# Two held weight tiles in place of three in the stages that end in a norm

## The chip, the cores and the metric

The kernel runs on one core of one Trainium2 chip. The metric is the device time of the program in microseconds (us). All arithmetic is float32 in two parts: each operand is split into a high part (rounded to the matmul format fp32r) and a low part (the remainder), and a product is three matmuls, high x high, high x low, low x high.

## What is computed

One sequence of 512 tokens with 1024 features goes through two transformer blocks. Cut to what matters here:

```python
def first_block(x, ...):
    h = rms_norm(x, attn_norm)
    ...                                  # four mixers, gated and merged
    x = x + merged @ w_merge_out         # stage "wmerge", ends in a norm
    h = rms_norm(x, ffn_norm)
    act = silu(h @ w_gate) * (h @ w_up)
    return x + act @ w_down              # "ffn1", second half "ffn1d1" ends in a norm

def second_block(x, mem, ...):
    h = rmsnorm(x, norm_mix_w)
    x = x + nsa_mixer(h, ...)            # its output projection: stage "nsaO", ends in a norm
    h = rmsnorm(x, norm_cross_w)
    x = x + cross_attention(h, rmsnorm(mem, mem_norm_w))   # keys "ckT", values "cv", output "cao"
    h = rmsnorm(x, norm_ffn_w)
    x = x + ffn(h)                       # "ffn2", second half "ffn2d1"
    return rmsnorm(x, final_norm_w)      # the last norm goes straight to the output
```

## The kernel before

**Weights.** All weights come in one fixed list, `plan`, in tiles of 128 x 1024 numbers (512 KB). SyncE loads them into `ring` (six buffers). ScalarE writes the high part to `w_high` (`split_high`, L333 to L343), GpSimd then writes the low part to `w_low` (`split_low`, L345 to L351); both have three buffers (`SPLIT = 3`), taken in turn. `split_high(a, end)` splits all tiles up to number `end - 1` that are not split yet, and waits for tile n until TensorE has used tile n - 3 (semaphore `w_used`). `tile_for` makes TensorE wait for the low part (`w_lo`). On each engine instructions run in the order in which they are written, so a split that waits holds up all that stands behind it on ScalarE.

**Token stages.** `token_stage` (L537) multiplies activations by a weight of 1024 output columns in two halves of 512 (chunks c = 0 and 1); each of the four token tiles of 128 rows has a PSUM bank for each half. A half of the wmerge, nsaO and cao weights is `per` = 4 weight tiles with two k-steps each; a half of an FFN down projection (11 k-steps) is `per` = 6 tiles, the last with a single k-step and 128 x 512 numbers. A k-step on one token tile is three matmuls of 512 columns (L363, L364, L365 in `product`).

Chunk 0 goes weight tile by weight tile, each over all four token tiles. Chunk 1 of a stage that ends in a norm is done in two parts. Its first `per - held` weight tiles go like chunk 0. The last `held` = 3 ("held" tiles) stay in their buffers, while TensorE goes token tile by token tile through all of them (the per-token part); thus x of token tile 0 is complete early, and its norm can begin while TensorE works on tile 1.

**The norm of a token tile** (`NormTiles`): VectorE adds PSUM to x (L750, `residual_add`), ScalarE squares and sums this half (L406) and takes the root (L423), VectorE inverts it (L431) and scales the tile in two halves (L436); TensorE transposes it in eight blocks (L447, `turn`), ScalarE copies the high part of the transposed tile into `hT` (L460, `high_part`), VectorE writes the low part into `hL` (L466, `low_part`). TensorE does the transposes of tile t - 1 behind the products of tile t, VectorE does the low parts of tile t - 1 behind the scale of tile t, and ScalarE does the high parts of tile t - 1 behind the root of tile t. The transposes of the last tile stand at the stage's end; for nsaO they stand behind the second tile of the next stage, ckT (`last_norm_turn`). In the last stage, ffn2d1, nothing is transposed: the scaled tiles are stored.

**nsaO** does one thing more: between chunk 1's first part and the per-token part TensorE transposes the normalized memory (L481), and ScalarE and VectorE copy it into `memT` and `memL` (L526, L532), which ckT needs. On ScalarE this stands ahead of the next split.

**Next stages.** After wmerge and cao comes an FFN, whose first products need `hT`, `hL` of all tokens (512 columns). After nsaO comes ckT, 8 weight tiles of the cross-attention keys over 256 memory columns (`feature_stage`). After ffn1d1 all engines meet in a block in which GpSimd clears the semaphores of the stages (`clear_stage`), and then the sparse attention's projections start.

Of the kernel before, what the change touches and what calls it, by code (L numbers as in the profile page):

```python
# [63 lines left out]
SPLIT = 3  # L64

PLAIN = 2


C_ID = 0
# [98 lines left out]
def build(nc, w, out):  # L168

    ctx = ExitStack()  # L170
    with ctx:
        def sb(name, shape, scope=ctx, dt=F32):
            return scope.enter_context(nc.sbuf_tensor(name, list(shape), dt))
# [62 lines left out]
        def weight_plan():  # L236
# [10 lines left out]
            for f0 in range(0, NF, FG):  # L247
                for f in range(f0, f0 + FG):
                    if f >= PLAIN:
                        seven_at.append(len(plan))  # L250
# [23 lines left out]
            for f0 in range(0, NF, FG):  # L274
                for f in range(f0, f0 + FG):
                    if f >= PLAIN:
                        seven_at.append(len(plan))
# [34 lines left out]
        def tile_view(buf, n, depth):  # L312
            _, _, k, width = plan[n]
            at_ = n % RING if depth == RING else place_of[n]
            return buf[:, at_, 0:k * width].rearrange("p (k c) -> p k c", c=width)

        def wait_loaded(eng, n):
            eng.wait_ge(w_ready[n % RING], 16 * (n // RING + 1))
# [14 lines left out]
        def split_high(a, end):  # L333

            while state["high"] < min(end, len(plan)):
                n = state["high"]
                wait_loaded(a, n)
                if n in freed:
                    a.wait_ge(u_used, freed[n])
                elif n >= SPLIT:  # L340
                    a.wait_ge(w_used, n - SPLIT + 1)
                nc.scalar.activation(tile_view(w_high, n, SPLIT), tile_view(ring, n, RING), ACT.Copy).then_inc(w_hi, 1)  # L342
                state["high"] += 1  # L343
# [10 lines left out]
        def tile_for(pe, n, name):  # L354

            assert plan[n][0] == name, (plan[n][0], name, n)
            pe.wait_ge(w_lo, plain_no[n] + 1)
            return tile_view(w_high, n, SPLIT), tile_view(w_low, n, SPLIT)

        def product(ps, stationary, moving, first, last):  # L360

            (sh, sl), (mh, ml_) = stationary, moving
            nc.tensor.matmul(ps, lhsT=sh, rhs=mh, start=first, stop=False)  # L363
            nc.tensor.matmul(ps, lhsT=sh, rhs=ml_, start=False, stop=False)  # L364
            return nc.tensor.matmul(ps, lhsT=sl, rhs=mh, start=False, stop=last)  # L365
# [171 lines left out]
        def token_stage(block, name, actT, kt, chunks, evac, engines, tiles=NT, norm_gain=None, norm_dst=None,  # L537
# [9 lines left out]
            slots, n = [], state["used"]  # L547
            for wname, width in chunks:
                per = -(-kt // (1024 // width))
                slots.append((n, per, width, wname))  # L550
                n += per
            with ExitStack() as sc:
                out_v, out_a, chain, tile_done = (sem(f"{name}_{k}", sc) for k in ("outv", "outa", "chain", "tile"))
                norm = NormTiles(f"{name}n", sc, x, norm_gain, norm_dst, True,
                                 banks[len(chunks) % 2], *norm_bufs) if norm_gain is not None else None
                store = norm is not None and norm_dst is None

                @block.tensor
                def _(pe):
                    for c, (n0, per, width, wname) in enumerate(slots):  # L560
                        if c >= 2:
                            by_v = sum(n_v[:c - 1])
                            by_a = tiles * (c - 1) - by_v
                            if by_v:
                                pe.wait_ge(out_v, by_v)
                            if by_a:
                                pe.wait_ge(out_a, by_a)

                        def products(s, kk, wh, wl, t):
                            k = s * (1024 // width) + kk  # L570
                            tok_ = slice(t * P, (t + 1) * P)
                            if k == 0 and c < 2:
                                vacant(pe, c * tiles + t)
                            if c == 0 and t == 0:
                                ready(pe, k)
                            return product(bank[banks[c % 2][t]][:, 0:width], (actT[0][:, place[k], tok_], actT[1][:, place[k], tok_]),
                                           (wh[:, kk, :], wl[:, kk, :]), k == 0, k == kt - 1)

                        held = min(SPLIT, per) if norm is not None and c == len(slots) - 1 else 0
                        for s in range(per - held):  # L580
                            wh, wl = tile_for(pe, n0 + s, wname)
                            for kk in range(plan[n0 + s][2]):
                                for t in range(tiles):
                                    mm = products(s, kk, wh, wl, t)
                                if kk == plan[n0 + s][2] - 1:
                                    mm.then_inc(w_used, 1)
                                if c == 0:
                                    behind(pe, s * (1024 // width) + kk)
                        if held and between is not None:
                            pe.wait_ge(out_v, tiles)  # L590
                            between["pe"](pe)
                        for t in range(tiles if held else 0):
                            for s in range(per - held, per):
                                wh, wl = tile_for(pe, n0 + s, wname)
                                for kk in range(plan[n0 + s][2]):
                                    mm = products(s, kk, wh, wl, t)
                                if t == tiles - 1:
                                    mm.then_inc(w_used, 1)
                            if t < tiles - 1:
                                mm.then_inc(tile_done, 1)  # L600
                            if t >= 1 and not store:
                                if t == 1:
                                    pe.wait_ge(out_v, tiles)
                                    if between is not None:
                                        between["turn"](pe)
                                norm.turn(pe, t - 1)
                        if held and not store and last_turn:
                            norm.turn(pe, tiles - 1)
# [36 lines left out]
                @block.scalar  # L645
                def _(a):
                    if sum(n_v) < tiles * len(chunks):
                        empty(a, False)
                    if norm is not None:
                        (n0, per, width, _) = slots[-1]  # L650
                        split_high(a, n0 + SPLIT)
                        for t in range(tiles):
                            a.wait_ge(out_v, t + 1)
                            norm.square(a, t, 0, BANK)
                        if between is not None:
                            between["a"](a)
                        split_high(a, n0 + per)
                        for t in range(tiles):
                            a.wait_ge(out_v, tiles + t + 1)
                            norm.square(a, t, BANK, BANK)  # L660
                            norm.root(a, t)
                            if t >= 1 and not store:
                                norm.high_part(a, t - 1)
                            if t == tiles - 2:
                                split_high(a, n0 + per - min(SPLIT, per) + SPLIT + 1)
                        split_high(a, n0 + per - min(SPLIT, per) + SPLIT + 2)
                        if not store:
                            norm.high_part(a, tiles - 1)
                    if ahead is not None:
                        split_high(a, n)  # L670
                        ahead["high"](a)
                    else:
                        split_high(a, n + SPLIT)
# [1059 lines left out]
        def ffn_stage(block, name, gate_w, up_w, actT, bufs, taps, f0, plain, r0, sets, act_bank, ready, vacant, spare_free):  # L1733
# [13 lines left out]
            def lifts(r):  # L1747

                ahead_ = FG - PLAIN
                return r + 1 - (r > ahead_) - (r > ahead_ + 2 * FG - PLAIN)  # L1750

# [257 lines left out]
        def ffn(block, name, gate_w, up_w, down_w, taps, norm_gain, norm_dst, normed_before, r0):  # L2009

            with ExitStack() as sc:
# [12 lines left out]
                g = sb(f"{name}_g", [P, 2, S + 2], sc) if taps is not None else None  # L2024
                r1 = r0 + FG - PLAIN
                seven = Seven(sums, lambda r: 7 if r < r1 else 6 if r > r1 else None)
# [3 lines left out]

                low, acted = ffn_stage(block, f"{name}u0", gate_w, up_w, actT, bufs, taps, 0, PLAIN, r0, ((0, 1, 2), (3, 4, 5)), 6,
                                       Normed(normed_before), None, lambda a: a.wait_ge(normed_before.low, 2 * NT))
# [91 lines left out]
        n0 = state["used"]  # L2124
# [847 lines left out]
```

## Time and profile before

| | us |
|---|---|
| time, median of 3 runs (1845.04 to 1845.82) | 1845.63 |
| the profiled execution: its own time | 1847.51 |
| its span in the profile | 1845.7 |
| TensorE (PE) busy | 1772.8 (96%) |
| VectorE (DVE), ScalarE (ACT), GpSimd (POOL) busy | 941.2, 825.5, 954.7 |
| mean granted TensorE clock, share of full | 0.98 |

The profile's timeline gives for each group of instructions the start and the duration in us, the engine, the line of the kernel (L12 is line 12), the operation, what it writes and reads, and in brackets how long the engine had been idle before and which instruction ended that. Matmul ends are modelled; the starts are records. What matters for the time is idle time of TensorE and what ends last at a stage's boundary, since an engine that is busy half the time can still be late at one place.

### The profile page before, as it was taken

How to read it: one execution, taken by the hardware profiler on the slowest of the kernel's cores; microseconds unless marked ns; L12 is line 12 of the kernel's file. 1: busy time of each engine (PE TensorE's matmuls, PEld its weight loads, DVE VectorE, ACT ScalarE, POOL GpSimd, SP SyncE). 2: the span in 40 equal slices, each digit the busy share in tenths (PEclk: the TensorE clock that was granted, in tenths of full speed). 3: DMA queues.
4: the chain of work that ended last, by engine and by line, in shares of the span. 5: the costliest groups of instructions: out<-in, count | busy, mean ns of one | idle time of the engine just before them, and what ended most of it. 6: DMA issues, size and time to landing. Idle time of an engine off the chain costs nothing. (4 is left out here: it accounts for less than half of the span.)

```text
span 1845.7 us, 27645 instructions
## 1 busy us (share of the span) xinstructions
PE 1772.8 (96%) x10494; PEld 1551.0 (84%) x10494; DVE 941.2 (51%) x1590; ACT 825.5 (45%) x1649; POOL 954.7 (52%) x697
## 2 busy tenths in 40 slices
PE   6999999999998999999979999999899989999998
PEld 4998777778887998899868988888788779989996
DVE  2444233345446772475048337995323288717842
ACT  4223434323334652455236327885434356515643
POOL 2453322224443775577436417994463247747862
PEclk8999999999999999999989988999999989999999
DMA  6232121113352223233324312011251223333341
GB/s 226 80 92 58 44 60 41 55 44 97 89 182 80 87 97 115 80 115 109 120 66 127 114 34 69 2 36 58 92 160 60 78 69 92 109 109 92 93 137 46
DMA packets 222900, 162.15 MB, mean 88 GB/s; under 512 B 9768, under 2 KB 197296, under 8 KB 222768
## 3 DMA queue, kind: packets, MB, share of 16 engines
q1 hardware_dynamic: 221712, 159.32, 28.1%
q8 instruction: 84, 1.38, 0.3%
q10 hardware_dynamic: 1056, 1.06, 0.2%
q14 instruction: 48, 0.39, 0.1%
HBM read 156.15 MB, written 2.11 MB: 86 GB/s over the span
## 5 line engine op out<-in xcount | busy, mean ns | idle before, releaser
L350 POOL TENSOR_TENSOR w_low<-ring,w_high 128x1024 fp32r<-128x1024 f32 (+2 forms) x223 | 484.2, 2175 | 639.5 <-ACT w_high L342 639.3
L363 PE MATMUL psum<-hT,w_high 128*128 128x512 f32 (+1 forms) x1072 | 378.2, 353 | 9.9 <-PEq L185 6.4
L342 ACT ACTIVATE w_high<-ring 128x1024 fp32r<-128x1024 f32 (+2 forms) x223 | 212.2, 955 | 383.4 <-PE psum L365 383.4
L364 PE MATMUL psum<-hL,w_high 128*128 128x512 f32 (+1 forms) x1072 | 371.0, 346 | 0.0
L365 PE MATMUL psum<-hT,w_low 128*128 128x512 f32 (+1 forms) x1072 | 370.7, 346 | 0.0
L363 PEld LDWEIGHTS psum<-hT,w_high 128*128 128x128 f32 x1072 | 206.7, 193 | 38.3 <-issue 11.8
L365 PEld LDWEIGHTS psum<-hT,w_low 128*128 128x128 f32 x1072 | 206.1, 192 | 24.9
L364 PEld LDWEIGHTS psum<-hL,w_high 128*128 128x128 f32 x1072 | 206.8, 193 | 21.6
L1711 POOL TENSOR_TENSOR w_low<-ffn_sums,w_high 128x512 fp32r<-128x512 f32 x120 | 169.3, 1425 | 50.4 <-ACT w_high L1706 50.0
L1711 POOL TENSOR_TENSOR w_low<-ring,w_high 128x512 fp32r<-128x512 f32 x120 | 155.4, 1298 | 60.8 <-ACT w_high L1706 54.3
L363 PE MATMUL psum<-ffn_th,w_high 128*128 128x256 f32 x640 | 181.6, 284 | 5.0 <-DVE ffn_g L1945 3.4
L365 PE MATMUL psum<-ffn_th,w_low 128*128 128x256 f32 x640 | 181.4, 283 | 0.0
L364 PE MATMUL psum<-ffn_tl,w_high 128*128 128x256 f32 x640 | 181.3, 283 | 0.0
L750 DVE TENSOR_TENSOR x<-x,psum 128x512 f32<-128x512 f32 x56 | 36.0, 683 | 232.2 <-PE psum L365 232.2
L363 PE MATMUL psum<-w_high,ffn_act 128*128 128x512 f32 x352 | 137.2, 390 | 0.0
L364 PE MATMUL psum<-w_low,ffn_act 128*128 128x512 f32 x352 | 137.0, 389 | 0.0
L365 PE MATMUL psum<-w_high,ffn_act 128*128 128x512 f32 x352 | 136.9, 389 | 0.0
L363 PEld LDWEIGHTS psum<-ffn_th,w_high 128*128 128x128 f32 x640 | 123.0, 192 | 5.6 <-DVE ffn_g L1945 3.8
L365 PEld LDWEIGHTS psum<-ffn_th,w_low 128*128 128x128 f32 x640 | 123.1, 192 | 0.0
L364 PEld LDWEIGHTS psum<-ffn_tl,w_high 128*128 128x128 f32 x640 | 123.0, 192 | 0.0
L363 PE MATMUL psum<-w_high,hT 128*128 128x256 f32 (+2 forms) x320 | 106.4, 333 | 3.6 <-POOL w_low L350 2.9
L1706 ACT ACTIVATE w_high<-ring 128x512 fp32r<-128x512 f32 x120 | 75.2, 630 | 73.0 <-PE psum L365 72.9
(418 smaller groups left out, 3766.1 us busy)
## 6 DMA issues: line engine op xcount, KB each, us to landing
ring<-in_w_in SPq DMA_DIRECT2D x58, 512.0 KB, 3.4
ring<-in_ffn_w_up SPq DMA_DIRECT2D x44, 512.0 KB, 3.7
ring<-in_w_gate SPq DMA_DIRECT2D x22, 512.0 KB, 3.7
ring<-in_w_up SPq DMA_DIRECT2D x22, 512.0 KB, 4.7
ring<-in_w_down SPq DMA_DIRECT2D x20, 512.0 KB, 3.7
ring<-in_ffn_w_down SPq DMA_DIRECT2D x20, 512.0 KB, 3.8
ring<-in_nsa_w_in SPq DMA_DIRECT2D x18, 512.0 KB, 3.5
ring<-in_ca_wkv SPq DMA_DIRECT2D x16, 512.0 KB, 3.6
```

Source lines behind the costliest of these rows:

```text
L342: nc.scalar.activation(tile_view(w_high, n, SPLIT), tile_view(ring, n, RING), ACT.Copy).then_inc(w_hi, 1)
L350: nc.gpsimd.tensor_tensor(tile_view(w_low, n, SPLIT), tile_view(ring, n, RING), tile_view(w_high, n, SPLIT), ALU.subtract).then_inc(w_lo, 1)
L363: nc.tensor.matmul(ps, lhsT=sh, rhs=mh, start=first, stop=False)
L364: nc.tensor.matmul(ps, lhsT=sh, rhs=ml_, start=False, stop=False)
L365: return nc.tensor.matmul(ps, lhsT=sl, rhs=mh, start=False, stop=last)
L750: return nc.vector.tensor_tensor(dst, dst, ps, ALU.add)
L1706: nc.scalar.activation(operand_place(w_high, r, j), self.source(r, name), ACT.Copy).then_inc(u_high, 1)
L1711: nc.gpsimd.tensor_tensor(operand_place(w_low, r, j), self.source(r, name), operand_place(w_high, r, j), ALU.subtract).then_inc(u_low, 1)
```

## The change

A new constant `HELD = 2` sets how many weight tiles the per-token part keeps. In chunk 1 of the five stages wmerge, ffn1d1, nsaO, cao and ffn2d1 one more weight tile is multiplied over all token tiles ahead of the per-token part, and ScalarE's three splits of the next stage's first tiles stand earlier: the first ahead of the per-token part, the second behind token tile 2, the third behind the last token tile's root, ahead of its high parts. Each split's condition (tile n - 3 used) is the same.

```diff
 PLAIN = 2
+
+HELD = 2
...
-                        held = min(SPLIT, per) if norm is not None and c == len(slots) - 1 else 0
+                        held = HELD if norm is not None and c == len(slots) - 1 else 0
                         for s in range(per - held):
...
                         if between is not None:
                             between["a"](a)
-                        split_high(a, n0 + per)
+
+                        split_high(a, n0 + per - HELD + SPLIT)
                         for t in range(tiles):
                             a.wait_ge(out_v, tiles + t + 1)
                             norm.square(a, t, BANK, BANK)
...
                             if t == tiles - 2:
-                                split_high(a, n0 + per - min(SPLIT, per) + SPLIT + 1)
-                        split_high(a, n0 + per - min(SPLIT, per) + SPLIT + 2)
+                                split_high(a, n0 + per - HELD + SPLIT + 1)
+                        split_high(a, n0 + per - HELD + SPLIT + 2)
                         if not store:
                             norm.high_part(a, tiles - 1)
```

On TensorE the 24 matmuls of the third tile from the end (two k-steps, four token tiles) now stand ahead of the per-token part, and each token tile is followed by its predecessor's eight transposes after 12 matmuls in place of 18 (in ffn1d1 9 in place of 15). In nsaO the 16 transposes of the memory stand behind those 24 matmuls too. VectorE, GpSimd and SyncE have the same instructions in the same order.

ScalarE in wmerge, from the four squares of chunk 0 to the copies of the second token tile's high parts (L342 splits, L406 squares, L423 roots, L460 high parts), before:

```order
L406 ACTIVATE wnorm_h,stat<-x 128x512 x4
L342 ACTIVATE w_high<-ring 128x1024
L406 ACTIVATE wnorm_h,stat<-x 128x512
L423 ACT_TABLE_LOAD
L423 ACTIVATE stat<-stat 128x1
```

After (lines of the changed kernel, L344 is the split):

```order
L408 ACTIVATE wnorm_h,stat<-x 128x512 x4
L344 ACTIVATE w_high<-ring 128x1024 x2
L408 ACTIVATE wnorm_h,stat<-x 128x512
L425 ACT_TABLE_LOAD
L425 ACTIVATE stat<-stat 128x1
```

The first split of the next stage's weights has come to stand beside the last own one, ahead of the first token tile's square.

ScalarE at the end of nsaO and the start of ckT (L370 copies of ckT's products), before:

```order
L406 ACTIVATE cross_h,stat<-x 128x512
L423 ACTIVATE stat<-stat 128x1
L460 ACTIVATE hT<-psum 128x4x128 x2
L342 ACTIVATE w_high<-ring 128x1024
L460 ACTIVATE hT<-psum 128x4x128 x2
L342 ACTIVATE w_high<-ring 128x1024
L718 UNCONDITIONAL_BRANCH
L370 ACTIVATE ckT_15219<-psum 128x256
```

After:

```order
L408 ACTIVATE cross_h,stat<-x 128x512
L425 ACTIVATE stat<-stat 128x1
L462 ACTIVATE hT<-psum 128x4x128 x2
L344 ACTIVATE w_high<-ring 128x1024
L462 ACTIVATE hT<-psum 128x4x128 x2
L721 UNCONDITIONAL_BRANCH
L372 ACTIVATE ckT_15213<-psum 128x256
```

The split behind the last token tile's high parts is gone from there; what stands ahead of them is now the split of ckT's third tile, no longer its second.

## Rows read from the trace of the kernel before

**Rows 1.** The page: busy us, share of the span, instructions.

```profile
PE 1772.8 (96%) x10494; PEld 1551.0 (84%) x10494; DVE 941.2 (51%) x1590; ACT 825.5 (45%) x1649; POOL 954.7 (52%) x697
```

**Rows 2.** Timeline of TensorE, wmerge: start us, us, engine line [idle before].

```profile
556.47 0.39 PE L363 MATMUL psum<-w_high,mT 128*128 128x512 f32 x1
...
557.15 0.39 PE L363 MATMUL psum<-w_high,mT 128*128 128x512 f32 x1
...
561.68 0.50 PE L363 MATMUL psum<-w_high,mT 128*128 128x512 f32 x1 [0.97 <-POOL w_low L350]
...
567.62 1.23 PE L447 MATMUL psum<-const,wnorm_h 128*128 128x128 f32 x8 [0.21 <-DVE wnorm_h L436]
...
572.79 1.03 PE L447 MATMUL psum<-const,wnorm_h 128*128 128x128 f32 x8
...
577.76 1.03 PE L447 MATMUL psum<-const,wnorm_h 128*128 128x128 f32 x8
...
580.77 1.32 PE L447 MATMUL psum<-const,wnorm_h 128*128 128x128 f32 x8 [1.97 <-DVE wnorm_h L436]
...
583.82 0.79 PE L363 MATMUL psum<-hT,w_high 128*128 128x512 f32 x1 [1.74 <-DVE hL L466]
```

**Rows 3.** Timeline of VectorE and ScalarE, wmerge's per-token part.

```profile
563.37 0.69 DVE L750 TENSOR_TENSOR x<-x,psum 128x512 f32<-128x512 f32 x1 [6.58 <-PE psum L365]
...
564.83 1.28 ACT L423 ACT_TABLE_LOAD   x1
...
568.05 0.68 DVE L750 TENSOR_TENSOR x<-x,psum 128x512 f32<-128x512 f32 x1
...
577.96 0.69 DVE L750 TENSOR_TENSOR x<-x,psum 128x512 f32<-128x512 f32 x1 [0.36 <-PE psum L365]
```

**Rows 4.** Timeline of VectorE, ffn1d1: adds of token tiles 0, 2 and 3.

```profile
920.35 0.69 DVE L750 TENSOR_TENSOR x<-x,psum 128x512 f32<-128x512 f32 x1 [15.52 <-PE psum L365]
...
929.56 0.68 DVE L750 TENSOR_TENSOR x<-x,psum 128x512 f32<-128x512 f32 x1
...
934.08 0.68 DVE L750 TENSOR_TENSOR x<-x,psum 128x512 f32<-128x512 f32 x1
```

**Rows 5.** Timeline of VectorE, ffn2d1: first and last add.

```profile
1827.92 0.69 DVE L750 TENSOR_TENSOR x<-x,psum 128x512 f32<-128x512 f32 x1 [15.52 <-PE psum L365]
...
1839.26 0.68 DVE L750 TENSOR_TENSOR x<-x,psum 128x512 f32<-128x512 f32 x1
```

**Rows 6.** Timeline of all engines, end of ffn1d1.

```profile
936.70 1.06 ACT L342 ACTIVATE w_high<-ring 128x1024 fp32r<-128x1024 f32 x1
...
937.84 4.66 POOL L350 TENSOR_TENSOR w_low<-ring,w_high 128x1024 fp32r<-128x1024 f32 x2 [2.15 <-ACT w_high L342]
...
944.60 0.77 PE L363 MATMUL psum<-hT,w_high 128*128 128x512 f32 x1 [6.40 <-PEq L185]
```

**Rows 7.** Timeline of TensorE and of VectorE's first add, nsaO and ckT.

```profile
1287.08 1.91 PE L481 MATMUL psum<-const,mem 128*128 128x128 f32 x16
...
1293.27 0.50 PE L363 MATMUL psum<-w_high,hT 128*128 128x512 f32 x1 [1.55 <-POOL w_low L350]
...
1294.96 0.69 DVE L750 TENSOR_TENSOR x<-x,psum 128x512 f32<-128x512 f32 x1 [4.08 <-PE psum L365]
...
1310.33 0.36 PE L363 MATMUL psum<-memT,w_high 128*128 128x256 f32 x1 [0.50 <-POOL w_low L350]
...
1315.27 0.36 PE L363 MATMUL psum<-memT,w_high 128*128 128x256 f32 x1 [1.84 <-POOL w_low L350]
...
1323.45 0.36 PE L363 MATMUL psum<-memT,w_high 128*128 128x256 f32 x1 [4.20 <-POOL w_low L350]
```

**Rows 8.** Windows view: stretch, us, busy (instructions), granted clock, DMA share, GB/s.

```profile
584.00:590.00 6.00, 6.00 (x21) 4.79 (x22) 6.00 (x4) 0.00 (x0) 3.40 (x2) 0.75 0.54 154
...
1324.00:1328.00 4.00, 4.00 (x23) 4.00 (x22) 0.00 (x0) 0.00 (x0) 3.99 (x2) 0.57 0.65 215
1328.00:1334.00 6.00, 6.00 (x52) 6.00 (x51) 0.85 (x2) 2.82 (x5) 4.03 (x2) 1.00 0.48 162
```

## The prediction, before the changed kernel was run

> **What bounds the kernel now.** I read the page's shares first [rows 1]: TensorE is busy 96% of the span, so only places where TensorE stands still, or where the program ends behind another engine, can change the time much. The median of the runs is 1845.63 us; the profiled execution's own time is 1847.51 us with a span of 1845.7, so I add my sum to the span and carry the same sum to the median.
>
> Next I looked only where the change acts: the last half-width chunk of the five token stages that end in a norm (wmerge, ffn1d1, nsaO, cao, ffn2d1). The PE timeline of wmerge [rows 2] shows the rate first: three products of 512 columns start 0.68 us apart in all, so one is 0.227 us, 24 of them (one weight tile over four token tiles) are 5.44, 18 are 4.08 and 12 are 2.72. It then shows 0.97 us of waiting for the low part of the last weight tile, and at the end two stalls: 1.97 us before the last eight transposes and 1.74 before the next stage's first product, neither of which waits for weights.
>
> The rows of VectorE and ScalarE in the same stretch [rows 3] show a chain. For a token tile VectorE adds the product to x, waits for ScalarE's square and root, then scales; the next add stands behind the scale and behind the low parts of the tile before. The second add follows the first after 4.68 us, of which 1.28 are the load of ScalarE's table, in the first tile alone. In ffn1d1, where TensorE has only 15 products per token tile, the adds come every 4.52 us [rows 4]: that is the chain at its own pace. In wmerge TensorE needs 577.76 - 572.79 = 5.0 per tile (18 products and 0.9 for eight transposes), so there TensorE sets the pace and the chain has 0.4 us to spare in each tile.
>
> **Part 1, two held tiles in place of three.** The products are the same and so is their number. 24 of them move ahead of the per-token part, and each token tile keeps 12 behind it (9 in the two down projections, whose last weight tile has one k-step). Work between the start of the old held part and the first finished token tile goes from 18 products to 24 + 12, or from 15 to 24 + 9: 18 more in all five stages, 4.08 us. TensorE then needs only 2.72 + 0.9 = 3.6 us per tile (2.0 to 2.9 in the down projections) against 4.52 in the chain, so VectorE's chain takes over everywhere. It starts later and ends later; TensorE's lead over it is of no use to anybody.
>
> wmerge: the wait of 0.97 goes (the split starts at the same moment, and its consumer comes 24 - 6 products later), and with it about 0.2 for restarting (the product after the wait is shown with 0.50, the others with 0.39). First add: +4.08 - 0.97 - 0.24 = +2.9. From first to last add before: 577.96 - 563.37 = 14.59; after, by the chain, 4.68 + 2 x 4.52 = 13.72. Last add: +2.9 - 0.9 = **+2.0**. From the last add to the next stage's first product (583.82 - 577.96 = 5.86) nothing changes: it is one token tile's own scale, transposes, high and low parts.
>
> cao: the same rows recur (wait 0.97, adds 14.59 apart, 6.0 to the next stage), so **+2.0**.
>
> ffn2d1, the end of the program [rows 5]: there is no weight wait, and the last add follows the first after 11.34 us, the chain's own pace without transposes, already now. The whole chain moves by 4.08, and the program ends behind it: **+4.1**.
>
> ffn1d1: the last add moves by +4.1 as well (934.08 - 920.35 = 13.73 is already chain). What ends last here is another thing, which brings the second part in.
>
> **Part 2, the next stage's first weights.** Of the next stage's three tiles one is split (ScalarE, 1.06, then GpSimd, 2.4) before the per-token part, one behind the third token tile, one behind the last, ahead of the last high parts; before, it was none, one, one, one, the last of them behind the last high parts. No instruction is added. The early one costs nothing: ScalarE has done its squares and waits for the first add. Where the next stage is an FFN (wmerge, cao) it gains nothing either, since that stage's first product waits for hL [rows 2], and its first tile alone lasts 5.44 us.
>
> At ffn1d1's end [rows 6] it gains. All engines meet there to clear the stage's semaphores; the last to come is GpSimd, which ends its second split at 942.50, and TensorE starts at 944.60, 2.10 later. After the change only one split is left behind the last add: ScalarE at add + 2.62 (936.70 - 934.08), GpSimd 1.14 later for 2.4, so add + 6.15; with the add at 938.2 that is 944.3, and TensorE starts at 946.4. The shift of 4.1 shrinks to **+1.8**.
>
> nsaO, followed by ckT, is the one stage with a net gain [rows 7]. In it a split of the last own tile stands behind the copies of the memory's transposes (1287.08), and the product that needs it starts 6.19 later (1293.27). That chain moves by 5.44 as a whole: the transposes come after both early tiles, TensorE waits 2.9 us in place of 1.55, first add +5.4. No table is loaded here, so the second add follows after 4.68 - 1.28 = 3.4 us, the others after 4.6 and 4.52: first at 1300.4, third at 1308.4, last at 1312.9. The third tile's transposes start 2.8 behind its add (580.77 - 577.96) and take 1.0, so they end at 1312.3; before, they ended at 1309.8 (1310.33 less the wait). Now the waits: ckT's first three tiles waited 0.50, 1.84 and 4.20 us for their low parts, the last because its split stood behind the high parts of the last token tile, whose transposes TensorE runs only after ckT's second tile. That knot is undone. A ckT tile takes 24 products of some 0.12 (52 were counted in 6 us at full clock [rows 8]), 2.88, so two end at 1318.1, the transposes at 1319.1, and the third tile's low part (last add + 6.15) is there at 1319.1: third tile at 1319.2 where it started at 1323.45. The fourth now waits about 1.5 for its split, which still stands behind the high parts, and starts at 1323.6. Before, the third tile lost 4 x 0.43 = 1.7 us to a lower clock [rows 8], so the fourth started at about 1328.0. Gain: **-4.4**, taken because no long idle stretch of TensorE stands ahead of that tile any more; -2.8 if the half-speed stretch stays.
>
> **Sum.** 2.0 + 2.0 + 4.1 + 1.8 - 4.4 = +5.5 us: 1851.2 for the span, 1851.1 for the median.
>
> **A rule against the rows.** The largest waits of TensorE in these stages are those for weights: 0.97 twice, 1.55, 0.50, 1.84 and 4.20, together 10.0 us. If they were simply to go, and nothing else moved, the time would be 1835.6; for that the norm chain would have to fit behind TensorE's 3.6 us, and it is 4.52 wherever nothing else slows it [rows 4]. The Trainium skill, "Perfetto Trace Analysis", section Optimization Strategy, advises just this: find the gaps of the engine that counts, see what they wait for, and let that start sooner. By that rule alone the change is a gain of 10 us; by the rows only ckT gets one.
>
> **The clock.** The granted clock was 0.75 in the 6 us after wmerge's end, and 0.57 in four us of ckT after TensorE had waited 4.20, then 1.00 [rows 8]. The two levels are 1.2 and 2.4 GHz; the first of these stretches lost about 6 x 0.25 = 1.5 us. After the change TensorE idles more inside the per-token parts (1.6 us before wmerge's first transposes, 2.2 before ffn1d1's, 2.9 in nsaO) and longer before the last transposes (about 3.3 against 1.97). I cost this at nothing net: the slow stretches at stage starts exist already, and those inside the per-token part fall where TensorE has slack. The bounds are one such stretch less or more at three stage starts, plus or minus 4.5. The Trainium skill, "TensorE: Matmul & The Clock Gate", section Why this matters for your kernels, says that idle gaps between bursts of products drop the clock in mid-kernel; the rows agree, and it speaks against this change.
>
> **Rivals.**
> 1. The chain hides and the weight waits go: 1835.6. Against it stand the adds 4.52 apart. 3%. With a part of it (clock stretches vanish at the stage starts, ckT gains more, about -5 against the sum) the time is 1841 to 1842: another 3%.
> 2. The losses are halved: the slow stretches at two or three stage starts shrink by 1 to 1.5 us each, since their place against the restart shifts: 1847 to 1849. 17%.
> 3. Slower still, one mechanism: the 2.9 us wait in nsaO and the gaps of 1.6 and 2.2 us at the first transposes drop the clock within the per-token part. Twelve products at half speed take 5.4 us, more than the chain's 4.52, so TensorE sets the pace again. It decides once such a stretch covers more than 4 products per tile; a stretch costs up to 1.5, in three or four stages +4: 1855. 14%.
> 4. The forecast, +5.5 give or take 2: 63%.
>
> A measurement tells about 0.2% (3.7 us) from no change, that is 1849.3. Slower by more: the forecast, nearly all, with rival 3: 76%. Within 0.2%: 18%. Faster by more: 6%. The range from 1847.5 to 1855.5 takes in rival 2 from 1847.5 up, rival 3, and the clock's bounds.
>
> **What would show it.** VectorE's adds 4.5 to 4.7 us apart in wmerge, nsaO and cao with no wait for TensorE before them; no TensorE wait for weights in wmerge and cao, some 2.9 in nsaO; ckT's third tile without the 4.20; ScalarE's split ahead of the last high parts; the distance from the last add to the program's end unchanged. Adds 5 us apart, or a third ckT tile that still waits 4 us, would refute me; so would a clock of 0.5 within the per-token part.

## The result, and the profile after

| | before | after |
|---|---|---|
| time, median of 8 runs each (us) | 1845.41 (1843.98 to 1847.32) | 1851.91 (1846.97 to 1853.26) |
| ratio after / before | | 1.0028, 95% interval 1.0017 to 1.0040 |
| profiled execution: own time, span | 1847.51, 1845.7 | 1851.4, 1849.6 |

The change makes the kernel slower by 0.28%, some 5.2 us (3.1 to 7.4); the ratio goes by the means, and the medians lie 6.5 us apart. 1851.1 was forecast for the median.

The eight executions of the kernel before differ by 3.3 us among themselves, those of the changed one by 6.3, which is as much as the effect. So I read the trace stage by stage: how much later an event is than its twin of before, and how much of that arises within the stage. Lines of the changed kernel are 2 or 3 higher: L753 is the add, L449 the transposes, L365 the first of three products, L344 and L352 the splits.

TensorE in wmerge, timeline after (answers to [rows 2]):

```profile
570.11 1.23 PE L449 MATMUL psum<-const,wnorm_h 128*128 128x128 f32 x8 [1.57 <-DVE wnorm_h L438]
...
573.92 1.03 PE L449 MATMUL psum<-const,wnorm_h 128*128 128x128 f32 x8
...
577.86 1.32 PE L449 MATMUL psum<-const,wnorm_h 128*128 128x128 f32 x8 [0.18 <-DVE wnorm_h L438]
582.38 1.61 PE L449 MATMUL psum<-const,wnorm_h 128*128 128x128 f32 x8 [3.20 <-DVE wnorm_h L438]
585.44 0.79 PE L365 MATMUL psum<-hT,w_high 128*128 128x512 f32 x1 [1.44 <-DVE hL L468]
```

VectorE's adds in the same stage (answers to [rows 3]):

```profile
565.86 0.69 DVE L753 TENSOR_TENSOR x<-x,psum 128x512 f32<-128x512 f32 x1 [9.40 <-PE psum L367]
...
570.54 0.68 DVE L753 TENSOR_TENSOR x<-x,psum 128x512 f32<-128x512 f32 x1
...
575.07 0.68 DVE L753 TENSOR_TENSOR x<-x,psum 128x512 f32<-128x512 f32 x1
...
579.59 0.68 DVE L753 TENSOR_TENSOR x<-x,psum 128x512 f32<-128x512 f32 x1
```

The wait for weights (0.97) is gone. In its place TensorE waits 1.57 us for the first scaled tile and 3.20, not 1.97, for the last. The adds come 4.68, 4.53 and 4.52 us apart, and only the first still waits for TensorE: VectorE had been idle 9.40 us before it, where it was 6.58. The chain has become the bound, as forecast: from the first add to the last it takes 13.73 us (13.72 forecast).

The end of ffn1d1, all engines (answers to [rows 4] and [rows 6]; the first row is the last add):

```profile
940.47 0.68 DVE L753 TENSOR_TENSOR x<-x,psum 128x512 f32<-128x512 f32 x1
...
943.09 1.06 ACT L344 ACTIVATE w_high<-ring 128x1024 fp32r<-128x1024 f32 x1
...
944.22 2.36 POOL L352 TENSOR_TENSOR w_low<-ring,w_high 128x1024 fp32r<-128x1024 f32 x1 [2.17 <-ACT w_high L344]
...
948.69 0.77 PE L365 MATMUL psum<-hT,w_high 128*128 128x512 f32 x1 [3.46 <-PEq L187]
```

One split of GpSimd stands behind the last add, not two, and ends 6.11 us after it; TensorE starts 2.11 later.

TensorE in nsaO and ckT, with VectorE's first add (answers to [rows 7]):

```profile
1295.36 1.91 PE L483 MATMUL psum<-const,mem 128*128 128x128 f32 x16
...
1301.54 0.50 PE L365 MATMUL psum<-w_high,hT 128*128 128x512 f32 x1 [2.90 <-POOL w_low L352]
...
1303.23 0.69 DVE L753 TENSOR_TENSOR x<-x,psum 128x512 f32<-128x512 f32 x1 [4.07 <-PE psum L367]
...
1320.86 1.03 PE L449 MATMUL psum<-const,cross_h 128*128 128x128 f32 x8
...
1326.40 0.35 PE L365 MATMUL psum<-memT,w_high 128*128 128x256 f32 x1 [1.33 <-POOL w_low L352]
```

The wait in nsaO grew from 1.55 to 2.90 (2.9 forecast). ckT's waits of 0.50, 1.84 and 4.20 are gone; one of 1.33 is left, ahead of its fourth tile (1.5 forecast).

The last stage, VectorE's first and last add (answers to [rows 5]):

```profile
1831.84 0.69 DVE L753 TENSOR_TENSOR x<-x,psum 128x512 f32<-128x512 f32 x1 [19.60 <-PE psum L367]
...
1843.17 0.68 DVE L753 TENSOR_TENSOR x<-x,psum 128x512 f32<-128x512 f32 x1
```

VectorE is idle 19.60 us ahead of the first add, where it was 15.52: 4.08 more, which is 18 products. The adds span 11.33 us, before 11.34, and the program ends 6.4 us behind the last add in both.

Stage by stage, in the two profiled executions. A stage starts at VectorE's adds of chunk 0; the stretch of nsaO ends at ScalarE's copy of ckT's fourth tile, and the last stage at its last add:

| stretch | how late at its start | at its end | arises in it | forecast |
|---|---|---|---|---|
| wmerge, to the next stage's first product | -0.33 | +1.62 | +1.95 | +2.0 |
| ffn1 | +1.62 | +2.31 | +0.69 | 0 |
| ffn1d1, to the first product behind it | +2.31 | +4.09 | +1.78 | +1.8 |
| sparse attention | +4.09 | +2.84 | -1.25 | 0 |
| nsaO and ckT's start | +2.84 | -1.41 | -4.25 | -4.4 |
| rest of the cross attention | -1.41 | -1.40 | 0.0 | 0 |
| cao | -1.40 | +0.72 | +2.12 | +2.0 |
| ffn2 | +0.72 | -0.17 | -0.89 | 0 |
| ffn2d1 | -0.17 | +3.92 | +4.09 | +4.1 |

The edited stages give 5.69 us against a forecast of 5.5. The unedited stretches gave 1.45 back in this pair of executions, and wmerge began 0.33 early, which leaves the span's 3.9.

### The profile page after: what moved, and what is told of

It is laid out like the page before. It is cut to its first block and busy times, and to the rows that moved or that the text cites. A ratio compares the mean times of both kernels' runs of the same rounds, so it can differ in the third digit from the quotient of the medians.

```text
span 1849.6 us, 27645 instructions
## 1 busy us (share of the span) xinstructions
PE 1774.0 (96%) x10494; PEld 1550.7 (84%) x10494; DVE 935.6 (51%) x1590; ACT 825.6 (45%) x1649; POOL 953.3 (52%) x697
## 3 DMA queue, kind: packets, MB, share of 16 engines
q1 hardware_dynamic: 221712, 159.32, 28.4%
HBM read 156.15 MB, written 2.11 MB: 86 GB/s over the span
## 5 line engine op out<-in xcount | busy, mean ns | idle before, releaser
L352 POOL TENSOR_TENSOR w_low<-ring,w_high 128x1024 fp32r<-128x1024 f32 (+2 forms) x223 | 482.0, 2165 | 642.6 <-ACT w_high L344 642.5
L344 ACT ACTIVATE w_high<-ring 128x1024 fp32r<-128x1024 f32 (+2 forms) x223 | 212.1, 955 | 397.8 <-PE psum L367 397.8
L365 PE MATMUL psum<-hT,w_high 128*128 128x512 f32 (+1 forms) x1072 | 377.4, 352 | 6.6 <-PEq L187 3.5
L365 PEld LDWEIGHTS psum<-hT,w_high 128*128 128x128 f32 x1072 | 206.3, 192 | 35.3 <-issue 9.0
L365 PE MATMUL psum<-ffn_th,w_high 128*128 128x256 f32 x640 | 181.7, 284 | 4.5 <-DVE ffn_g L1948 3.0
L753 DVE TENSOR_TENSOR x<-x,psum 128x512 f32<-128x512 f32 x56 | 35.9, 680 | 241.5 <-PE psum L367 241.5
L365 PE MATMUL psum<-w_high,ffn_act 128*128 128x512 f32 x352 | 137.7, 391 | 0.0
L365 PEld LDWEIGHTS psum<-ffn_th,w_high 128*128 128x128 f32 x640 | 123.0, 192 | 5.2 <-DVE ffn_g L1948 3.4
L365 PE MATMUL psum<-w_high,hT 128*128 128x256 f32 (+2 forms) x320 | 107.1, 335 | 4.9 <-POOL w_low L352 4.2
```

The lines of the kernel that those rows point to most:

```text
L352: nc.gpsimd.tensor_tensor(tile_view(w_low, n, SPLIT), tile_view(ring, n, RING), tile_view(w_high, n, SPLIT), ALU.subtract).then_inc(w_lo, 1)
L753: return nc.vector.tensor_tensor(dst, dst, ps, ALU.add)
```

## Experiments

The theories: A, VectorE's norm chain starts 18 products later and sets the end of each stage, and only ckT gives something back; B, the loss is a lower TensorE clock behind the longer idle stretches; C, the loss comes from the split that stands ahead of the per-token part. Diffs are against the changed kernel. In each the kernel before ran on the same chip; in the first group its median was 1847.43, in the second 1846.30, so ratios are what to compare.

### Two held tiles in nsaO alone

```diff
-HELD = 2
+HELD = {'nsaO': 2}
...
-                        held = HELD if norm is not None and c == len(slots) - 1 else 0
+                        held = HELD.get(name, SPLIT) if norm is not None and c == len(slots) - 1 else 0
```

(and `HELD.get(name, SPLIT)` in the three splits)

> Two held tiles in nsaO alone, three in the four other stages. Theory A (VectorE's norm chain starts 18 products later and sets the stage's end; only ckT gives something back): every loss is gone and the gain of 4.4 us at ckT is left, so 4.3 us under the kernel before, about 1841; ckT's third tile no longer waits 4.2 us. Theory B (the loss is a lower TensorE clock behind longer idle stretches, not the chain): nsaO has the longest new wait, 2.9 us, so this kernel keeps a good part of the loss, within 2 us of the kernel before or slower. Theory C (the loss is the extra split on ScalarE and GpSimd ahead of the per-token part): nsaO loses as the others do, no gain.

Measured: 1840.82 us, ratio 0.9971 (0.9961 to 0.9980), 5.4 us less than before. TensorE, timeline:

```profile
1297.64 0.50 PE L365 MATMUL psum<-w_high,hT 128*128 128x512 f32 x1 [2.90 <-POOL w_low L352]
...
1322.51 0.35 PE L365 MATMUL psum<-memT,w_high 128*128 128x256 f32 x1 [1.33 <-POOL w_low L352]
```

The same two waits as in the changed kernel, and a gain. B had to put a loss here, behind the longest new wait, and C too; neither holds for this stage.

### Two held tiles in the last stage alone

```diff
-HELD = 2
+HELD = {'ffn2d1': 2}
```

> Two held tiles in ffn2d1 alone, the last stage, behind which no matmul and no split stand. Theory A: first and last add 4.1 us later, the program 4.1 us longer than the kernel before, about 1849.5, adds still 4.7, 3.3 and 3.3 apart. Theory B: TensorE's clock has nothing left to slow, 0. Theory C: this stage splits nothing for a next one, 0.

Measured: 1849.97 us, ratio 1.0019 (1.0010 to 1.0029), 3.5 us more (1.8 to 5.4). VectorE's first and last add:

```profile
1831.88 0.69 DVE L753 TENSOR_TENSOR x<-x,psum 128x512 f32<-128x512 f32 x1 [19.60 <-PE psum L367]
...
1843.22 0.68 DVE L753 TENSOR_TENSOR x<-x,psum 128x512 f32<-128x512 f32 x1
```

Both are 3.96 later than in [rows 5], and the idle time ahead of the first is again 19.60. This stage splits nothing for another and no matmul follows, so B and C both gave 0. A stands.

### Two held tiles, the splits where they were

```diff
-                        split_high(a, n0 + per - HELD + SPLIT)
+                        split_high(a, n0 + per)
...
-                                split_high(a, n0 + per - HELD + SPLIT + 1)
-                        split_high(a, n0 + per - HELD + SPLIT + 2)
+                                split_high(a, n0 + per + 1)
+                        split_high(a, n0 + per + 2)
```

> Two held tiles in all five stages, but ScalarE's splits of the next stage's tiles stand where they stood in the kernel before (one behind token tile 2, one behind the last, one behind its high parts). Theory A: wmerge, cao and ffn2d1 lose the same 2.0, 2.0 and 4.1 us, ffn1d1 the whole 4.1 (GpSimd again ends two splits behind the last add), nsaO with ckT about 3.9 in place of a gain of 4.3: 16 us over the kernel before, about 1861.5, and ckT waits for its first three tiles again. Theory C (the early splits are what costs): as fast as the kernel before or close to it.

Measured: 1862.68 us, ratio 1.0087 (1.0072 to 1.0103), 16.1 us more. The end of ffn1d1, whose last add is again at 940.47 (GpSimd, then TensorE), and TensorE in ckT:

```profile
944.22 2.37 POOL L352 TENSOR_TENSOR w_low<-ring,w_high 128x1024 fp32r<-128x1024 f32 x1 [2.17 <-ACT w_high L344]
946.89 2.34 POOL L352 TENSOR_TENSOR w_low<-ring,w_high 128x1024 fp32r<-128x1024 f32 x1 [0.30 <-ACT w_high L344]
...
951.34 0.77 PE L365 MATMUL psum<-hT,w_high 128*128 128x512 f32 x1 [6.10 <-PEq L187]
...
1317.30 0.55 PE L365 MATMUL psum<-memT,w_high 128*128 128x256 f32 x1 [2.14 <-POOL w_low L352]
...
1330.05 0.35 PE L365 MATMUL psum<-memT,w_high 128*128 128x256 f32 x1 [4.21 <-POOL w_low L352]
```

The second split puts ffn1d1's end 2.65 us behind the changed kernel's (2.3 forecast), and ckT's 4.2 us wait is back. nsaO with ckT's start takes 3.89 us more than before (3.9 forecast), where the changed kernel takes 4.25 less. C falls: the earlier splits are the change's gain, some 11 us between this kernel and the changed one, and the two held tiles are its cost.

### The root's table loaded ahead

```diff
                         split_high(a, n0 + per - HELD + SPLIT)
+                        nc.scalar.activation(stat[:, 151:152], eps, ACT.Sqrt)
                         for t in range(tiles):
```

> The changed kernel with one more ScalarE instruction in each norm stage, a square root of one column whose result nobody reads, ahead of the per-token part, so that the root's table is loaded before the first add (1.28 us of the first token tile's chain). Theory A: the chain is what ends last in all five stages, and the table load lies on it in four (in nsaO none is loaded), so 4 x 1.28 = 5.1 us less than the changed kernel, about 1846.8; the second add follows the first after 3.4 us in place of 4.68. Theory B: TensorE's idle time barely changes, so under 2 us. Theory C: nothing, or a little slower for one more instruction on ScalarE.

Measured: 1845.32 us, ratio to before 0.9997 (0.9988 to 1.0005), where the changed kernel had 1.0028: 5.7 us less than it. wmerge, ScalarE and VectorE (L661 is the new line, L754 the add):

```profile
564.81 1.28 ACT L661 ACT_TABLE_LOAD   x1
...
566.39 0.69 DVE L754 TENSOR_TENSOR x<-x,psum 128x512 f32<-128x512 f32 x1 [9.40 <-PE psum L367]
...
569.79 0.68 DVE L754 TENSOR_TENSOR x<-x,psum 128x512 f32<-128x512 f32 x1
```

The load now ends before the first add, and the second add follows after 3.40 in place of 4.68. In the traces wmerge, ffn1d1, cao and ffn2d1 are each 1.27 or 1.28 us shorter than in the changed kernel, 5.1 together, the forecast. So the chain is what ends last in these four stages of the changed kernel. That the change put it there is shown by the stages and by the runs around this one, not by this run alone: ffn1d1 and ffn2d1 were bound by the chain before too.

### One held tile

```diff
-HELD = 2
+HELD = 1
...
-                        split_high(a, n0 + per - HELD + SPLIT + 2)
+                        split_high(a, n + SPLIT)
```

(With one held tile the unedited third split would reach one tile too far; `n + SPLIT` ends with the next stage's third tile, as before.)

> One held tile in all five stages: another 24 products move ahead of each per-token part, so the first finished token tile comes 18 products later once more. Theory A, against the kernel before: ffn2d1 +8.2; wmerge and cao +6.0 each (36 products are 8.2, less the 1.26 of weight wait and the 0.9 by which the chain is quicker from first to last add); ffn1d1 +5.5, since VectorE's low parts now end last there, GpSimd having nothing left to split; nsaO with ckT about +0.9. Sum 26.6, about 1872. If the loss came from the clock or from anything that does not grow with the delay of the first token tile, it would stay near the changed kernel, within 1850 to 1858.

Measured: 1872.77 us, ratio 1.0136 (1.0118 to 1.0154), 25.1 us more (21.8 to 28.4), 26.6 forecast. The last stage's first add:

```profile
1856.04 0.69 DVE L753 TENSOR_TENSOR x<-x,psum 128x512 f32<-128x512 f32 x1 [23.68 <-PE psum L367]
```

VectorE's idle time ahead of it goes 15.52, 19.60, 23.68 with three, two and one held tiles: 4.08 each time. In the same trace the last adds of wmerge and cao are each 6.04 us later within their stage than before (6.0 forecast), and ffn1d1 ends 5.36 later (5.5 forecast). nsaO with ckT's start missed its forecast: 2.47 us more than before, not 0.9, with TensorE's weight wait in nsaO grown to 4.28.

### Three held tiles, the order in nsaO alone

```diff
-HELD = 2
+HELD = 3
...
-                        split_high(a, n0 + per - HELD + SPLIT + 2)
+                        split_high(a, n0 + per - HELD + SPLIT + 2 + (0 if last_turn else 1))
```

(`last_turn` is false in nsaO alone; with three held tiles all other splits stand where they stood before.)

> Three held tiles everywhere, as in the kernel before; the only edit is that in nsaO the split of ckT's third tile stands ahead of the last token tile's high parts on ScalarE, not behind them. If ckT's gain came from this order (my account), its third tile starts at about 1319.2 in place of 1323.45 and the fourth about 4.3 us earlier, with no norm chain delayed: 4.3 us under the kernel before, about 1841. The rival is that the gain came from the early first and second split, which only two held tiles allow: then the third tile gains nothing here and the time is that of the kernel before.

Measured: 1840.20 us, ratio 0.9969 (0.9957 to 0.9980), 5.7 us less. TensorE in ckT:

```profile
1310.66 0.36 PE L365 MATMUL psum<-memT,w_high 128*128 128x256 f32 x1 [1.84 <-POOL w_low L352]
...
1319.17 0.36 PE L365 MATMUL psum<-memT,w_high 128*128 128x256 f32 x1 [1.65 <-POOL w_low L352]
```

From nsaO's last weight wait (1288.66) the fourth tile, now at 1319.17, is 30.5 us away; before it was 34.6 (the fourth tile's first product started at 1327.89, less 1293.27), so 4.1 of the gain is the edit's. Nearly all of ckT's gain (4.25 in the changed kernel) is had with three held tiles: it came from one split's place in ScalarE's queue.

### The fourth tile's split ahead too

```diff
-                        split_high(a, n0 + per - HELD + SPLIT + 2)
+                        split_high(a, n0 + per - HELD + SPLIT + 2 + (0 if last_turn else 2))
```

(with `HELD = 3`)

> As the order-only kernel, with the split of ckT's fourth tile ahead of the last high parts too. The wait of some 1.5 us that is left ahead of the fourth tile goes: about 5.9 us under the kernel before, 1839.5. Rival: GpSimd, 2.4 us a tile, is behind anyway, and nothing more is gained.

Measured: 1837.85 us, ratio 0.9954 (0.9942 to 0.9965), 8.5 us less. TensorE's waits for weights in ckT are those two and no other:

```profile
1309.16 0.36 PE L365 MATMUL psum<-memT,w_high 128*128 128x256 f32 x1 [0.49 <-POOL w_low L352]
...
1314.11 0.36 PE L365 MATMUL psum<-memT,w_high 128*128 128x256 f32 x1 [1.85 <-POOL w_low L352]
```

The end of ckT's third tile (ScalarE's copy of it) comes 28.88 us behind nsaO's weight wait (1320.99 - 1292.11), before 34.82 (1328.09 - 1293.27): 5.9 less, the forecast. The 8.5 of the medians are more than that. In the profiled executions too other stretches are shorter that the edit doesn't touch: the sparse attention takes 334.53 us in place of 337.23, and from cao's last add to ffn2d1 it is 324.19 in place of 326.75.

### What the account would do instead

```diff
-HELD = 2
+HELD = 3
...
                         if between is not None:
+                            split_high(a, n0 + per)
                             between["a"](a)
 
                         split_high(a, n0 + per - HELD + SPLIT)
+                        nc.scalar.activation(stat[:, 151:152], eps, ACT.Sqrt)
...
-                        split_high(a, n0 + per - HELD + SPLIT + 2)
+                        split_high(a, n0 + per - HELD + SPLIT + 2 + (0 if last_turn else 2))
...
-                        split_high(a, n + SPLIT)
+                        split_high(a, n + (2 if name == 'ffn1d1' else SPLIT))
```

(`split_low` and `load_weights` stop at the same tile)

> What the account above would do instead of the change: three held tiles; nsaO's order as in the last kernel, and its own last tile split ahead of the memory's copies; the root's table loaded ahead of each per-token part; at the end of ffn1d1 the third next tile is split only behind the block that clears the semaphores. By theory A: ckT 5.9, nsaO's wait of 1.55 with its restart 1.8, ffn1d1 2.3 for GpSimd's split plus 1.3 for the table, ffn2d1 1.3, wmerge and cao 0.2 each because TensorE sets the pace there: 13 us under the kernel before, about 1832.5. If instead the sums of waits at stage ends are absorbed later, it stays above 1838.

Measured: 1833.34 us, ratio 0.9930 (0.9918 to 0.9942), 12.9 us less than before (10.7 to 15.1) and faster than both kernels. The end of ffn1d1:

```profile
936.84 2.36 POOL L352 TENSOR_TENSOR w_low<-ring,w_high 128x1024 fp32r<-128x1024 f32 x1 [2.16 <-ACT w_high L344]
...
941.31 0.77 PE L365 MATMUL psum<-hT,w_high 128*128 128x512 f32 x1 [3.65 <-PEq L187]
```

One split less stands ahead of the block that clears the semaphores. TensorE starts 40.40 us after the stage's chunk 0 adds (941.31 - 900.91), before 43.97: 3.57 less (3.6 forecast). nsaO's weight wait is gone, and its first add comes 1.85 us sooner after chunk 0 (1.8 forecast).

The parts agree less well than the sum. nsaO with ckT's start gained 6.26 us, not 7.7, because the 24 products of ckT's second tile took 4.41 us where they took 2.94 in the kernel with the fourth tile's split ahead:

```profile
1307.20 0.36 PE L365 MATMUL psum<-memT,w_high 128*128 128x256 f32 x1 [1.85 <-POOL w_low L352]
...
1311.61 1.07 PE L449 MATMUL psum<-const,cross_h 128*128 128x128 f32 x8
```

The granted clock was 0.55 from 1309 to 1312. The wait of 1.85 us ahead of these products is the same in both kernels, and why the clock fell in one of them stays open. wmerge and cao gained 0.56 and 0.68, not 0.2 each: there is no predecessor to transpose behind the first token tile, so with the table loaded the second add follows after 4.08 us, TensorE's 18 products. ffn2d1 gained 1.14 of 1.3. The edited stretches give 12.2 in all.

## Why the prediction was right

**The pace.** The forecast read the chain's pace from ffn1d1, 4.52 us per token tile, and carried it to the stages where TensorE had set the pace. After the change the adds of wmerge are 4.53 and 4.52 apart. TensorE's shorter per-token part bought nothing.

**The start.** 18 more products ahead of the first finished tile, 4.08 us, was shown in the last stage at 15.52, 19.60 and 23.68 us of VectorE idle time. The corrections in wmerge and cao (weight wait and restart gone, chain quicker from first to last add) came out at +1.95 and +2.12 for +2.0. These two stages are shown by the rows of the traces; no run edits them alone.

**What hides it.** In ffn1d1 the chain moved by the whole 4.08 and the stage's end by 1.78, since GpSimd had one split less behind the add. With the splits put back the end moved by 2.65 more.

**The gain.** ckT's -4.4 was measured at -4.25, and the cause given (a split queued behind copies that wait for transposes which TensorE does only after ckT's second tile) was confirmed by moving that split alone. The choice of -4.4 over -2.8 held as well: the granted clock was 1.00 from 1322 to 1326, and the third tile's 24 products took 2.95 us, before 4.44.

**The clock.** This is the step that rested on a choice, "nothing net", and it was the weakest. The prediction names a clock of 0.5 within the per-token part as a sign against it, and one came, in ffn1d1 behind a wait of 2.25 us:

```profile
930.99 1.69 PE L449 MATMUL psum<-const,ffn_norm_h 128*128 128x128 f32 x8 [2.25 <-DVE ffn_norm_h L438]
...
932.90 0.63 PE L366 MATMUL psum<-w_low,ffn_act 128*128 128x512 f32 x1
933.33 0.63 PE L367 MATMUL psum<-w_high,ffn_act 128*128 128x512 f32 x1
```

The products start 0.43 us apart, not 0.23, and the granted clock was 0.50 from 931.9 to 933.9. It cost nothing: a token tile has nine products there, and the adds stayed 4.53 and 4.52 apart. So the first half of rival 3 happened, in one of the stages that it names, and its consequence did not; the sign was too strict. With twelve products, where the prediction expected the harm, the clock stayed at 1.00 (570 to 574 in wmerge, 1301.5 to 1310 in nsaO behind the longest wait, 2.90, and 1472 to 1480 in cao), so what a fall would do there was not seen.

At a stage start "nothing net" did not quite hold in this pair: the windows view after has

```profile
584.00:590.00 6.00, 4.56 (x11) 3.60 (x12) 5.97 (x7) 0.60 (x1) 1.69 (x1) 0.50 0.36 106
```

a granted clock of 0.50 where it was 0.75 [rows 8], and 0.69 us more were lost up to ffn1d1; other unedited stretches gave 2.1 back. Both lie within what unedited kernels do by themselves. From wmerge's last add to ffn1d1's chunk 0 the kernel before and four experiments that leave this part as it was took 322.57 to 324.10 us (after 323.35); the sparse attention took 333.26 to 337.23 (after 335.98). An effect of the change on the clock of about 1 us at a stage start can be neither shown nor excluded. That forecast and measured time agree within 1 us is therefore in part luck; what the forecast earned is the 5.69 us of the edited stages for 5.5. The rule of the Trainium skill, "TensorE: Matmul & The Clock Gate", section Why this matters for your kernels, that idle gaps bring the clock down, agrees with the row of ffn1d1; it did not decide the sign here, since the last stage alone loses its 4 us with no matmul behind it.

**The rivals.** The gain of 10 us from the weight waits did not come (rival 1, and the advice of the Trainium skill, "Perfetto Trace Analysis", section Optimization Strategy, taken alone), although only 4.2 us of these waits are left (2.90 and 1.33). In wmerge and cao they had been covered by a chain that was nearly as late; in ckT alone, which reads `memT` and waits for no norm, taking them off gave time back. Nor did rival 2, losses halved by the clock: each edited stage came within 0.15 us of its forecast.

## What to carry to other kernels

Before taking waits off the busiest engine, add up the dependent chain of the next step at its own pace. Here it was 4.52 us per token tile against the engine's 5.0, so the engine's waits were little more than the chain's slack, and work moved ahead of the chain's first link came back as a loss: in full (4.1 us) where nothing else was gained, by half (2.0) where a weight wait went with it and TensorE had set the pace.

In a queue that runs in order look for an instruction that waits for something that another engine does only later, and put ready work ahead of it; that was worth 4 to 6 us here, and needed none of the change's cost.

At a place where all engines meet, list what each still has to do behind the last common event: one split less of GpSimd there was worth 2.3 us.

## What the hardware showed that I had not expected

Stretches that no kernel here edits take several us more or less from one execution to the next, and TensorE's granted clock differs with them. The windows view of the sparse attention, the kernel before and the order-only kernel in turn:

```profile
1040.00:1130.00 90.00, 84.23 (x494) 76.82 (x494) 43.03 (x92) 29.71 (x73) 28.69 (x30) 0.81 0.24 71
```

```profile
1040.00:1130.00 90.00, 83.52 (x521) 76.41 (x520) 47.49 (x101) 33.74 (x86) 33.32 (x37) 0.85 0.24 70
```

The granted clock was 0.85 in place of 0.81. The counts of products are not to be compared, since the work in these 90 us is shifted between the two. What can be compared is the distance between the same two events: from ffn1d1's end to nsaO's weight wait the second took 344.7 us (943.97 to 1288.66) against 348.7 (944.60 to 1293.27). Five kernels are the same up to nsaO: the one before and those with two held tiles in the last stage alone, two in nsaO alone, the fourth tile's split ahead, and the order in nsaO alone. Their sparse attention, 2025 matmuls in each, took 337.23, 337.23, 334.56, 334.53 and 333.26 us in this order, at a mean granted clock of 0.94, 0.94, 0.96, 0.96 and 0.95. The shortest is not the one with the highest clock, so the clock is part of the difference, and that it is all of it isn't shown. An edit of 2 us in such a kernel is better judged by distances between events in the trace than by medians of a few runs.
